# Two stages of a three-block forward pass: the opening modulation taken per weight tile with the context loaded behind it, and gates and output layer of the second block as seven-product block multiplications

## The edit

In the opening, the context is no longer loaded ahead of the modulation's weight tiles but behind five tiles; each of the four modulation tiles is multiplied, copied and turned by itself; x is scaled by its root alone while that goes on, and gain and shift of the modulation follow in one VectorE operation per chunk in the next stage. All of the context's norm moves into that next stage: its squares ahead of the evictions, its sums and its scaling as a lane from the second unit. In the second block the DenseStage is parted: queries, keys and values stay dense, the four half gates become seven-product parts of one SevenStage on three banks (only the very first pair plain), with the norm and rotation of queries and keys as its lane and two empty steps ahead of the key exchange. The output layer leaves its DenseStage and becomes a SevenStage of its own on eight banks, with the residual's addition by VectorE and the squares by ScalarE per pair of chunks.

```diff
+class Modulate(Side):
+
+
+    def __init__(self, norm, gain, shift):
+        self.norm, self.gain, self.shift = norm, gain, shift
+
+    def pe(self, pe):
+        yield
+
+    act = pe
+
+    def dve(self, dve):
+        norm = self.norm
+        for k in range(norm.kc):
+            at = norm.out[:, k, 0:norm.tokens]
+            norm.core.nc.vector.tensor_scalar(at, at, self.gain(k), self.shift(k), ALU.mult, ALU.add).then_inc(norm.s["shifted"].sem, norm.s["shifted"].add(1))
+        yield
+
+    def ready(self, pe, k):
+        pe.wait_ge(self.norm.s["shifted"].sem, self.norm.s["shifted"].at(k + 1))
...
+class SquaresLanded(Side):
+
+
+    def __init__(self, norm, landed, tables):
+        self.norm, self.landed, self.tables = norm, landed, tables
+
+    def pe(self, pe):
+        yield
+
+    def act(self, act):
+        norm = self.norm
+        self.landed(act)
+        for k in range(norm.kc):
+            norm.core.nc.scalar.activation(norm.squares[:, k, 0:norm.tokens], norm.x[:, k, 0:norm.tokens],
+                                           ACT.Square).then_inc(norm.s["squared"].sem, norm.s["squared"].add(1))
+        yield
+
+    def dve(self, dve):
+        self.landed(dve)
+        self.tables(dve)
...
-    norm_x = Norm(core, 0, x, KC, SEQ, S6[:, :, 0:SEQ], h, gain(0), D, shift=shift(0, 0), square="act")
-    norm_c = Norm(core, 1, ctx_x, KC, CTX, S5[:, :, 0:CTX], hc, gain(8), D, shift=shift(0, 1), square="act", banks=(0, 2, 7),
+    norm_x = Norm(core, 0, x, KC, SEQ, S6[:, :, 0:SEQ], h, None, D, square="act")
+    norm_c = Norm(core, 1, ctx_x, KC, CTX, S5[:, :, 0:CTX], hc, gain(8), D, shift=shift(0, 1), square="ahead", banks=(6, 7, 6),
...
-    pairs = [(core.common[:, :], dram["common"]), (p1, dram["p1"]), (x, dram["x"]), (ctx_x, dram["ctx"])]
+    pairs = [(core.common[:, :], dram["common"]), (p1, dram["p1"]), (x, dram["x"])]
...
             core.issue_weights(sp, 0)
-            sp.dma_start(core.area[:, 0:width], dram["first"]).then_inc(core.tables.sem, core.tables.add(16))
+            core.issue_weights(sp, 2)
+            landed_at["context"] = at_context.at(at_context.add(16))
+            sp.dma_start(ctx_x, dram["ctx"]).then_inc(at_context.sem, 16)
+            landed_at["tables"] = at_tables.at(at_tables.add(16))
+            sp.dma_start(core.area[:, 0:width], dram["first"]).then_inc(at_tables.sem, 16)
             core.done = 4
             core.issue_weights(sp, 4)
 
-            sp.wait_ge(core.tables.sem, core.tables.at(16))
-
         @block.tensor
         def _(pe):
-            loaded(pe, 4)
-            for side in sums:
-                for _ in side.steps("pe", pe):
-                    pass
-
-            pe.wait_ge(core.ada["silu"].sem, core.ada["silu"].at(1))
-            for i in range(4):
+
+            def modulation(i):
                 core.weight_ready(pe, i)
                 w = core.ring_tile(i)
                 for k in range(KC):
                     j = 32 * (k % 4)
-                    mm = nc.tensor.matmul(core.bank[3 + i][j:j + 32, :], silu_c[:, k, :], w[:, k, :], start=k < 4, stop=k >= 4)
+                    mm = nc.tensor.matmul(core.bank[3 + i % 3][j:j + 32, :], silu_c[:, k, :], w[:, k, :], start=k < 4, stop=k >= 4)
                 mm.then_inc(core.weight_used.sem, 1)
-            for i in range(4):
+
+            def turn(i):
 
                 pe.wait_ge(core.ada["rows"].sem, core.ada["rows"].at(i + 1))
                 for c in range(4):
                     j = 4 * i + c
                     mm = nc.tensor.matmul(core.bank[1][:, 2 * j:2 * j + 2], rows_a[:, i, c * P:(c + 1) * P], core.c("common", "pick16")[:, 0:2],
                                           start=True, stop=True)
-            mm.then_inc(core.ada["turned"].sem, core.ada["turned"].add(1))
+                return mm
+            loaded(pe, 3)
+            of_x = norm_x.pe_sums(pe)
+            next(of_x)
+            pe.wait_ge(core.ada["silu"].sem, core.ada["silu"].at(1))
+            modulation(0)
+            next(of_x)
+            turn(0)
+            modulation(1)
+            next(norm_x.pe_spread(pe))
+            turn(1)
+            modulation(2)
+            turn(2)
+            modulation(3)
+            turn(3).then_inc(core.ada["turned"].sem, core.ada["turned"].add(1))
 
         @block.scalar
         def _(act):
-            loaded(act, 4)
+
+            def rows(i):
+
+                act.wait_ge(core.weight_used.sem, i + 1)
+                nc.scalar.copy(rows_a[:, i, :], core.bank[3 + i % 3][:, :]).then_inc(core.ada["rows"].sem, core.ada["rows"].add(1))
+            loaded(act, 3)
             act.wait_ge(core.ada["cleared"].sem, core.ada["cleared"].at(1))
             nc.scalar.activation(silu_c[:, :, 0:2], cols("cc", 0, 16).rearrange("p (k j) -> p k j", j=2),
                                  ACT.Silu).then_inc(core.ada["silu"].sem, core.ada["silu"].add(1))
-            for side in sums:
-                for _ in side.steps("act", act):
-                    pass
+            of_x = norm_x.act_sums(act)
+            next(of_x)
+            next(of_x)
             for i in range(4):
-
-                act.wait_ge(core.weight_used.sem, i + 1)
-                nc.scalar.copy(rows_a[:, i, :], core.bank[3 + i][:, :]).then_inc(core.ada["rows"].sem, core.ada["rows"].add(1))
+                rows(i)
 
         @block.vector
         def _(dve):
             for e, at in core.eps.items():
                 nc.vector.memset(at, e)
             nc.vector.memset(core.work[:, 1536:1792], 0.0).then_inc(core.ada["cleared"].sem, core.ada["cleared"].add(1))
-            loaded(dve, 4)
+            loaded(dve, 3)
             nc.vector.tensor_scalar(core.sinks, cols("sink", 0, 16), 8.0, None, ALU.mult)
-            for side in sums:
-                for _ in side.steps("dve", dve):
-                    pass
+            of_x = norm_x.dve_sums(dve)
+            next(of_x)
+            next(of_x)
+
+            dve.wait_ge(norm_x.s["spread"].sem, norm_x.s["spread"].at(1))
+            for k in range(KC):
+                nc.vector.tensor_tensor(h[:, k, :], x[:, k, :], norm_x.spread, ALU.mult)
...
-    rest = [NormRest(norm_x), NormRest(norm_c)]
-    stage = DenseStage(core, jobs, banks=range(5), before=rest, loads=[(ws, dram["w_spatial"]), (bsB, dram["b_spatial"].partition_broadcast(P))])
-    stage.ready = {0: [rest[0].ready], 6: [rest[1].ready]}
+    until = lambda engine, count, name: engine.wait_ge(count.sem, landed_at[name])
+    modulate = Modulate(norm_x, gain(0), shift(0, 0))
+    squares_c = SquaresLanded(norm_c, lambda engine: until(engine, at_context, "context"), lambda engine: until(engine, at_tables, "tables"))
+    stage = DenseStage(core, jobs, banks=range(5), before=[modulate, squares_c], loads=[(ws, dram["w_spatial"]), (bsB, dram["b_spatial"].partition_broadcast(P))])
+    stage.ready = {0: [modulate.ready], 6: [norm_c.ready]}
+    stage.transfers = lambda sp: until(sp, at_tables, "tables")
...
-    stage.lanes = [(0, [ada]), (10, [rope_k, swap_k, swap_c, rope_q, Idle(2), channel])]
+    stage.lanes = [(0, [ada]), (1, [norm_c]), (10, [rope_k, swap_k, swap_c, rope_q, Idle(2), channel])]
...
-    def gate_to(to, i):
-
-        def evict(eng, ps, ch, t0, t1):
-            nc.scalar.wait_ge(outputs.s["step"].sem, outputs.s["step"].at(2 * 4))
-            return nc.scalar.activation(to[:, ch, t0:t1], ps, ACT.Sigmoid)
-        return units_of(of_h, T, evict, first=4 * i)
     again = NormAgain(core, 0, X, small[:, 32:48], lambda k: core.col("mix_g", k), H)
     y, bonus = S4[:, 0:4], S5[:, 0:4]
 
         side.pe = steps
     outputs_first(centred, again, KC)
     outputs_first(outputs, centred, 4)
-    outputs_first(normed, outputs, 4)
-    stage = DenseStage(core, [("q2", units_of(of_h, T, copy_to(core, q))), ("kv2", kv_groups), ("gb21", gate_to(gb, 1)), ("ga21", gate_to(ga, 1)),
-                              ("gb20", gate_to(gb, 0)), ("ga20", gate_to(ga, 0))], banks=range(3), before=[again],
-                       lanes=[(0, [centred, outputs, normed, turned, other])])
-    normed.first = lambda act, c: stage.wait_evicted(act, *(("q2", 2 * c + 1) if c < 4 else ("kv2", 1)))
+    DenseStage(core, [("q2", units_of(of_h, T, copy_to(core, q))), ("kv2", kv_groups)], banks=(0, 1, 2), before=[again],
+               lanes=[(0, [centred, outputs])]).run()
     turned.first = lambda pe, c: pe.wait_ge(normed.s["chunk"].sem, normed.s["chunk"].at(5))
-    stage.run()
+    free, pair_of = Carve(spare[:, :, :].rearrange("p k c -> p (k c)")), lambda t, c: t[:, c:c + 2, :]
+    scratch = Carve(core.work[:, T:])
+    input_sums = [*(free(2 * T) for _ in range(3)), core.slab[2][:, 6 * T:8 * T]]
+    in_halves = lambda k, a, b: H[:, 4 * k:4 * k + 4, a:b]
+
+    def gate(name, to, i, **how):
+        at = lambda p: pair_of(to, 4 * i + 2 * p)
+        return SevenProducts(core, f"{name}{i}", in_halves, T, input_sums, scratch, at,
```

(36 more changed lines are left out.)

## The program it belongs to

```python
# first block, opening
mod = jax.nn.silu(c) @ w_ada[l] + b_ada[l]              # 1024 -> 6 * 1024
sh1, sc1, g1, sh2, sc2, g2 = jnp.split(mod[:, None, :], 6, axis=-1)
mod_ctx = jax.nn.silu(c_ctx) @ w_ada[l] + b_ada[l]
csh1, csc1 = mod_ctx[:D], mod_ctx[D:2 * D]
h = modulate(rmsnorm(x, norm1_g[l]), sh1, sc1)          # h * (1 + scale) + shift
proj = h @ w_in[l]
hc = modulate(rmsnorm(ctx, norm1_g[l]), csh1, csc1)     # 256 context tokens
kv_ctx = hc @ w_in[l][:, OFF_K:OFF_GATE]
# second block (528 tokens: 16 meta tokens and 512)
u = rms_norm(h, mix_norm_g[i])
proj = u @ w_in[i]
p_rwkv, p_q, p_k, p_v, p_gate_a, p_gate_b = jnp.split(proj, IN_SPLITS, axis=-1)
# y_a: the recurrent mixer; y_b: attention on q and k, normed per head and rotated
merged = (jax.nn.sigmoid(p_gate_a) * (y_a @ w_branch_rwkv[i])
          + jax.nn.sigmoid(p_gate_b) * (y_b @ w_branch_attn[i]))
h = h + merged @ w_out[i]                               # then the feed-forward part
```

## Baseline

| what | before |
| --- | --- |
| time, median of 3 runs | 3789.33 us (3788.1 to 3790.58) |
| profiled execution: time, span | 3793.01 us, 3791.2 us |
| TensorE busy (MATMUL) | 3515.1 us, 93% |
| VectorE busy | 1254.6 us, 33% |
| ScalarE busy | 667.7 us, 18% |
| 0 to 48.8 us: TensorE busy, granted clock | 27.69 us, 0.83 |
| 0 to 48.8 us: DMA engines busy, rate | 0.98, 389 GB/s |
| 2250 to 2316 us (gates): TensorE busy, granted clock | 65.16 of 66 us, 1.00 |
| 2430 to 2490 us (output layer and before it): TensorE busy, clock | 60 of 60 us, 1.00 |

### Profiler output for the unedited kernel

One profiled execution on the slowest core, in us unless ns is written; L12 is line 12 of the kernel. 1 busy time (PEld: TensorE's weight loads), 2 busy tenths in 40 slices (PEclk: granted clock), 3 DMA queues, 4 the chain that ended last, 5 costly groups with the idle time before them and its releaser, 6 DMA issues. The chain is left out here.

```text
span 3791.2 us, 56148 instructions
## 1 busy us (share of the span) xinstructions
PE 3515.1 (93%) x24756; PEld 2331.1 (61%) x24756; DVE 1254.6 (33%) x2682; ACT 667.7 (18%) x1477; POOL 77.6 (2%) x128
## 2 busy tenths in 40 slices
PE   7999999898888889889888899999999999999997
PEld 5444678533323333247677787788888855887766
DVE  1211356310111101133666312325532623544344
ACT  2011550200000000013343114112100001101232
POOL 0000000000000000000222000000000000000000
PEclk8999999899999999999899999999999999999999
DMA  5333101799999999950000210222222111221110
GB/s 222 129 133 111 45 3 66 281 428 428 428 428 425 423 425 425 428 230 7 3 4 4 85 56 23 78 81 72 85 89 89 67 67 45 89 84 39 53 62 23
DMA packets 125843, 593.74 MB, mean 157 GB/s; under 512 B 7296, under 2 KB 37632, under 8 KB 99232
## 3 DMA queue, kind: packets, MB, share of 16 engines
q1 hardware_dynamic: 125600, 590.14, 39.0%
HBM read 588.02 MB, written 2.10 MB: 156 GB/s over the span
## 5 line engine op out<-in xcount | busy, mean ns | idle before, releaser
L393 PE MATMUL banks<-slabs,ring 128*128 128x264 f32 (+3 forms) x2504 | 743.3, 455 | 5.4 <-PEq L323 2.5
L2581 PE MATMUL banks<-slabs,ring 128*128 128x256 f32 (+1 forms) x3080 | 678.9, 381 | 0.0
L2581 PEld LDWEIGHTS banks<-slabs,ring 128*128 128x128 f32 x3080 | 583.7, 190 | 90.8 <-issue 7.0
L393 PEld LDWEIGHTS banks<-slabs,ring 128*128 128x128 f32 (+1 forms) x2504 | 471.2, 191 | 247.5 <-issue 185.5
L1920 PE MATMUL banks<-ring,slabs 128*64 128x512 f32 x2304 | 518.3, 598 | 83.3 <-DMA ring<-in_w_exp 71.5
L1920 PEld LDWEIGHTS banks<-ring,slabs 128*64 128x64 f32 x2304 | 163.2, 137 | 414.2 <-issue 318.8
L1920 PE MATMUL banks<-slabs 128*64 128x512 f32 x768 | 171.8, 596 | 21.3 <-DMA slabs<-in_w_exp 18.4
L2057 DVE TENSOR_TENSOR work<-work,banks 128x512 f32<-128x512 f32 x32 | 22.0, 688 | 486.3 <-PE banks L1920 486.3
L2786 PE MATMUL banks<-slabs,ring 128*128 128x264 f32 x768 | 172.4, 386 | 1.6 <-issue 1.6
L2786 PEld LDWEIGHTS banks<-slabs,ring 128*128 128x128 f32 x768 | 145.8, 190 | 26.8 <-issue 1.9
L393 PE MATMUL banks<-ring,slabs 128*128 128x512 f32 (+3 forms) x560 | 158.7, 439 | 0.8 <-PEq L323 0.8
(11 more groups left out here) (529 smaller groups left out, 3759.1 us busy)
## 6 DMA issues: line engine op xcount, KB each, us to landing
ring<-in_w_exp SPq DMA_DIRECT2D x144, 2048.0 KB, 15.8
slabs<-in_w_exp SPq DMA_DIRECT2D x48, 2048.0 KB, 32.2
ring<-in_w_in SPq DMA_DIRECT2D x19, 2048.0 KB, 11.1
ring<-in_w_ff SPq DMA_DIRECT2D x16, 2048.0 KB, 8.3
ring<-in_even_w_in SPq DMA_DIRECT2D x14, 2048.0 KB, 7.8
ring<-in_w_ada SPq DMA_DIRECT2D x12, 2048.0 KB, 8.5
ring<-in_w_out SPq DMA_DIRECT2D x4, 2048.0 KB, 7.6
ring<-in_even_w_out SPq DMA_DIRECT2D x4, 2048.0 KB, 7.8
```

Of the source, the lines that this page charges most:

```text
L393: mm = core.nc.tensor.matmul(to, lhsT, rhs, start=kk0 + k < g, stop=kk0 + k >= kcs - g)
L2581: last = mm(self.bank[p, which], a[:, k, :], b[:, k, :], start=k == 0, stop=k == h - 1)
```

## Expected

TensorE was taken to bound the second block where the change acts, and the loads the opening. Opening 7, gates 7 and output layer 2 summed to 16 us saved, giving 3773 us, range 3766 to 3782.

## Timing with the edit

Run time stayed within half a per cent, down by 0.36%.

| what | before | after |
| --- | --- | --- |
| time, median of 6 runs | 3789.95 us (3784.74 to 3796.45) | 3776.78 us (3772.97 to 3780.04) |
| ratio, 95% interval | | 0.9964 (0.9955 to 0.9974) |
| span of the profiled execution | 3791.2 us | 3776.2 us |
| TensorE busy | 3515.1 us | 3490.8 us |
| VectorE busy | 1254.6 us | 1319.4 us |

The kernel is faster by 0.36% (0.26 to 0.45%), which is 13.6 us (9.9 to 17.1) by the ratio; the medians differ by 13.2. In the two traces the span falls by 15.0 us while TensorE's busy time falls by 24.3, so 9.3 us of new idle time came with the saved work.

What follows compares the result with a forecast made beforehand.

Steps and rivals of the forecast that it cites:

- The opening, forecast 7 us: Kernel's start: first main product at 39 instead of 48.77, 10 us earlier, less some 3 us for the context's norm.
- a quarter of the turns: Opening: only the last quarter of the turns, 1.75 us, remains behind the fourth modulation tile, which should land near 32.
- The context's norm: First block's main stage: the norm, until now hidden behind the loads, then costs TensorE some 3 us.
- The gates, forecast 7 us net of 12.5: Second block's gates: seven pairs save four products each, 28 or 12.5 us; after the losses, net 7.
- the barrier: Second block's gates: the new barrier costs 0.7 us of the saving.
- the wait of the sums for the squares of the first four chunks: Second block's gates: query squares now stand directly ahead of their sums; waits for them cost 2.6 us.
- the wait for those of the fifth chunk: Second block's gates: waiting for the fifth chunk's squares costs about 1.1 us.
- the longer tail: Second block's gates: a longer tail at the stage's end costs 1.1 us.
- The rival of stalls on three banks: Gates: TensorE waits about 1.5 us at some twenty lane steps; with norm stalls, ends near 3809 us; slower given 0.03.
- the 6 us of that rival: Same slow-side rival: the context's norm stalls the first units by 6 us more.
- The output layer, forecast 2 us: Second block's end: 12 products saved, 5.3 us, less 1.3 of exposed evictions and 2 for addition and squares; net 2.

## Afterwards

### Why the prediction was right, and where its terms were off

**The total.** Forecast was 3773 us in a range of 3766 to 3782, and 16 us less than before; measured were 3776.78 us, 13.6 us less (9.9 to 17.1). The main cause of the outcome is two savings of about equal size. The first block's main products start some 8 us earlier (at 38.37 us in the mean of four traces instead of 46.43 in the mean of two), because less stands ahead of the last modulation tile and less behind it. And the second block does 40 matrix products fewer, 17.8 us of TensorE by count, of which its stages kept 6.0 us. With the opening's change alone the kernel took 0.9983 of the time of before (0.9973 to 0.9992), 6.4 us less; with the second block's change alone 0.9986 (0.9976 to 0.9995), 5.3 us less. The sum, 11.7 us, lies inside the interval of the whole.

**The opening, forecast 7 us: 6.2 by traces, 6.4 by times.** The forecast was that the fourth modulation tile arrives near 32 us, that only a quarter of the turns stands behind it, that the first main product starts at 39 us, and that the context's norm costs 3 us of the main stage. Measured: tile's products at 31.06, first main product at 38.79 (38.37 in the mean of four runs). The mechanisms were tested one at a time. With the context loaded ahead of the tiles again, the first attention started 2.7 us later than the mean of the four; with all turns held back behind the fourth tile it started 5.2 us later, and the first main product came 12.07 us behind the start of that tile's products instead of 6.64 to 7.73. The turns ran at half clock in that run, for 6.99 us; at full clock, 3.87 us, they would have cost 3.1 us less. The context's norm cost 1.8 us rather than 3: its products take 1.80 us of the main stage in the trace of the whole change, and from the first main product to the end of the keys' and values' products it was 45.6 us in the mean of four runs with the change and 43.8 in the mean of two without it. The forecast took its starting point, 48.77 us, from one trace, in which the 32 turning records ran at half clock for 6.99 us; another run of the same unchanged opening did them in 3.87 and started its main products at 44.09. A starting point 2.3 us above the mean of those two runs made the gain look too large, a norm sized 1.2 us too dear made it look too small, and the two partly cancelled.

**The gates, forecast 7 us net of 12.5: 4.2 measured, and 1.1 of it lost in the attention behind.** This is the term that was mis-sized most. The count was right: 28 matrix products fewer at 0.446 us. Of the losses named, the barrier (0.84 against 0.7), the wait of the sums for the squares of the first four chunks of queries and keys (1.01 idle and 1.58 of slower sums, against 2.6), the wait for those of the fifth chunk (1.10 against 1.1) and the longer tail (1.06 against 1.1) came as forecast. That they are real was shown by moving all five squares ahead of ScalarE's first eviction in that stage: its TensorE work fell from 125.51 to 121.71 us. Missing from the sum were a wait of 0.90 us for the reciprocal, which stands on VectorE behind the end of a product pair, 0.23 us for a weight difference, and what is left over, which no wait shows: 1.2 us in the traced pair, where the stage gained 4.55 us. That TensorE loses it by starting anew at each stop does not fit: with two of its stops gone, only 0.11 us came back beyond the waits and the slower sums. It stays open.

**The attention was taken as unchanged and was not.** The forecast had no term for it. It took 82.00 us in both runs with dense gates and 82.90 to 83.35 us in all six with the block products, with the granted clock at 0.72 in the mean of its first 12 us instead of 0.86. Cutting TensorE's idle time ahead of it from 1.90 to 1.02 us, by leaving most of the last sigmoid out, did not bring it back: it took 83.35 us. What lowers the clock there stays open.

**The rival of stalls on three banks did not happen.** The way to the slow side was some twenty stalls of 1.5 us, from VectorE's long line on three banks. VectorE worked 58.11 of 127.30 us in the gates' stage, and TensorE waited once for a weight difference, for 0.23 us. Nor did the context's norm stall the first units by the 6 us of that rival: the stage in which it now stands is 1.8 us longer, no more than its products take.

**The output layer, forecast 2 us: 1.8.** Twelve products fewer are 5.3 us by count. Evictions exposed by the new barrier (TensorE idles 1.26 us there) and the tail of addition (1.26 us) and squares (1.08 us) in a row, with 3.17 us of idle time where there were 1.22, take 3.2 us of it. Neither was taken away by itself in a run.

**What the times add.** By stages the change is worth 6.2 + 4.2 - 1.1 + 1.8 = 11.1 us; the forecast's terms added up to 16, so they were 5 us too high together, and the total came closer than its terms did. The traced pair shows 15.0. Of what the stages do not explain there, 1.9 us lie between the first block's attention and the second block's start, in code that is the same in both kernels and that ranges from 1705.8 to 1712.7 us in eight traces; the rest is what the pair has above the means in the opening (1.0), the gates and the attention, and 0.4 us behind the output layer. That the measured 13.6 us lies above 11.1 is scatter as far as these runs can tell: 11.1 lies inside its interval. Differences of single runs of under some 7 us say nothing here; the durations of stages do.

### What to carry to other kernels

Block products with fewer multiplications pay what the products cost, less every wait that the old unit order hid. Before trading, list what the side work took from neighbours that will be gone: here 3.8 of 12.5 us went because squares that had run during the products of keys and values came to stand directly ahead of the sums that read them, and moving them ahead of the first eviction gave them back. Where a chain follows the last of several loads, do per load all that can be done per load, and send what nobody needs yet behind it. And take a starting point near a program's first loads from more than one trace.

### What the runs showed of the hardware

- The same instructions at the same place ran at 2.4 GHz in one execution and at 1.2 in another: 32 turning records took 3.87 or 6.99 us, after TensorE had idled 2.04 or 3.36 us for a load. The first main product moved by 4.68 us, 4.00 of them behind the start of the fourth tile's products. The idle time ahead does not order such cases: behind the same 1.31 us of idle time, eight such records took 1.87 us in one execution and 1.05 in another.
- At the start of the second block's attention the granted clock was full in all eight traces, behind idle times of 0.84 to 1.90 us at the barrier. It fell to half 1.5 to 3.4 us behind the attention's start, in or just behind a wait of 1.6 us that TensorE has inside the attention. In the first 12 us its mean was 0.86 in the two traces with dense gates ahead and 0.72 in the six with block products ahead. Cutting the idle time at the barrier from 1.90 to 1.02 us left it at 0.72; no run here says what sets the moment of the fall.
